# The load stage of a hybrid decoder layer: two token blocks of u and q in quarters, and ScalarE's order changed

## The edit

TensorE's order in the load stage is written out anew: blocks 0 and 1, of u and of q, are computed in quarters of 128 tokens, and the other units are dealt to the tiles by a new table. ScalarE does six tiles' squares first and not nine, and the squares of the other tiles stand at other places among the evictions.

```diff
-    a = [u for b in LOAD_BL for u in units_load(b)]
-    return a[0:7] + [a[8], a[7]] + a[9:]
+    return [u for b in LOAD_BL for u in units_load(b)]
...
-        def pe_quarter(pe, n):
+        def pe_quarter(pe, x, n):
             pe.wait_ge(*due("dve_xnT", ORDER[n]))
             if n == 0:
-                w_ready(pe, "u", 0)
+                w_ready(pe, x, 0)
+            b, part = divmod(n, 4)
             for row in range(2):
-                use = ("u", row, 0)
-                if n == 0:
+                use = (x, row, b)
+                if part == 0:
                     pe_claim(pe, use)
...
-            for n in range(4):
-                pe_tile(pe, ORDER[n + 2])
-                pe_quarter(pe, n)
-            for n in range(4):
-                pe_gate(pe, ORDER[n])
+            pe_tile(pe, ORDER[2])
+            pe_tile(pe, ORDER[3])
+            pe_quarter(pe, "u", 0)
+            pe_quarter(pe, "u", 1)
+            pe_quarter(pe, "u", 2)
+            pe_tile(pe, ORDER[4])
+            pe_quarter(pe, "u", 3)
+            pe_gate(pe, ORDER[0])
+            pe_quarter(pe, "q", 0)
+            pe_quarter(pe, "q", 1)
+            pe_quarter(pe, "q", 2)
+            pe_quarter(pe, "q", 3)
+            pe_tile(pe, ORDER[5])
+            pe_quarter(pe, "u", 4)
+            pe_quarter(pe, "q", 4)
+            pe_gate(pe, ORDER[1])
+            pe_gate(pe, ORDER[2])
+            pe_gate(pe, ORDER[3])
             pe_tile(pe, ORDER[6])
+            pe_quarter(pe, "u", 5)
+            pe_quarter(pe, "q", 5)
             pe_gate(pe, ORDER[4])
-            slots = {7: (2, 3), 8: (3, 4), 9: (4, 5), 10: (5, 6), 11: (6, 8), 12: (8, 10), 13: (10, 12), 14: (12, 13), 15: (13, 14),
-                     16: (14, 15), 17: (15, 20)}
-            for n in range(7, 18):
+            pe_tile(pe, ORDER[7])
+            pe_quarter(pe, "u", 6)
+            pe_quarter(pe, "q", 6)
+            pe_gate(pe, ORDER[5])
+            pe_tile(pe, ORDER[8])
+            pe_quarter(pe, "u", 7)
+            pe_quarter(pe, "q", 7)
+            pe_gate(pe, ORDER[6])
+            slots = {9: (8, 9), 10: (9, 11), 11: (11, 12), 12: (12, 12), 13: (12, 13), 14: (13, 14), 15: (14, 15), 16: (15, 16), 17: (16, 20)}
+            for n in range(9, 18):
                 pe_tile(pe, ORDER[n])
                 a, b = slots[n]
-                for x in u[a:b - 1]:
+                for x in u[a:b]:
                     pe_block(pe, x)
-                if n == 17:
-                    pe_gate(pe, ORDER[16])
-                    pe_gate(pe, ORDER[17])
-                else:
+                    if n == 17 and x == u[a]:
+                        pe_gate(pe, ORDER[16])
+                        pe_gate(pe, ORDER[17])
+                if n < 17:
                     pe_gate(pe, ORDER[n - 2])
-                    if n == 16:
-                        pe_gate(pe, ORDER[15])
-                pe_block(pe, u[b - 1])
+                if n == 16:
+                    pe_gate(pe, ORDER[15])
...
-            for n in range(9):
+            for n in range(6):
                 act_tile(act, ORDER[n])
             u = units_all_load()
-            behind = {1: 9, 2: 10, 3: 11, 4: 12, 5: 13, 7: 14, 9: 15, 11: 16, 12: 17}
+            behind = {1: (6, 8), 3: (8, 14), 7: (14, 16), 8: (16, 17), 10: (17, 18)}
             for i in range(20):
                 act_unit(act, u[i])
                 if i in behind:
-                    act_tile(act, ORDER[behind[i]])
+                    for n in range(*behind[i]):
+                        act_tile(act, ORDER[n])
```

More of the change, by code:

```diff
@@ L663, in pe_gate @@
                 ins.then_inc(*tick("pe_gate"))
-        def pe_quarter(pe, n):
+        def pe_quarter(pe, x, n):
             pe.wait_ge(*due("dve_xnT", ORDER[n]))
             if n == 0:
-                w_ready(pe, "u", 0)
+                w_ready(pe, x, 0)
+            b, part = divmod(n, 4)
             for row in range(2):
-                use = ("u", row, 0)
-                if n == 0:
+                use = (x, row, b)
+                if part == 0:
                     pe_claim(pe, use)
-                wt = wslot[W_SLOT[("u", 0)]]
+                wt = wslot[W_SLOT[(x, 0)]]
                 for k in range(8):
-                    ins = pe.matmul(out=ps[:, bank_of[use], 128 * n:128 * n + 128], lhsT=wt[:, k, 128 * row:128 * row + 128],
+                    ins = pe.matmul(out=ps[:, bank_of[use], 128 * part:128 * part + 128], lhsT=wt[:, k, 128 * row:128 * row + 128],
                                     rhs=xnT[:, k, 128 * n:128 * n + 128], start=(k == 0), stop=(k == 7))
-                if n == 3:
-                    ins.then_inc(*tick("pe_u", row, 0))
+                if part == 3:
+                    ins.then_inc(*tick(f"pe_{x}", row, b))
         def pe_block(pe, use):
```

## The program it belongs to

```
xn   = rms_norm(h, norm_w)                       # (B, T, 1024)
proj = xn @ w_in                                 # 7176 columns
u_a, z_a, q, k, v, o, z_b, i_pre, f_pre = split(proj)
# pooling branch: trailing means of u_a, per-group map, times silu(z_a)
# mLSTM branch: q, k, v chunk by chunk, gates from i_pre, f_pre, times sigmoid(o) and silu(z_b)
y    = concat([y_a, y_b]) @ w_out
out  = rms_norm(h + y, normf_w)                  # and the states
```

## Where the time went without the edit

| | |
|---|---|
| time, median of 3 runs | 691.27 us (691.08 to 691.35) |
| the profiled execution's own time | 691.22 us |
| its span, slowest core (core 3) | 689.6 us |
| spans of the 8 cores | 685.2 to 689.6 us |
| TensorE (PE) busy | 659.8 us, 96% |
| VectorE (DVE) busy | 408.3 us, 59% |
| ScalarE (ACT) busy | 297.4 us, 43% |
| chain that ended last | PE 91%, DMA 5%, issue 1%, DVE 1%, ACT 1% |
| TensorE waiting for tiles (line 651), 0 to 70 us | 16.0 us in 4 waits, the longest 9.3 us |
| TensorE waiting for u's weights | 2.1 us, once |
| GpSimd issues the load of wg, the gate weights | 6.76 us after the span's start |

### Profiler output for the unedited kernel

The page is one execution under the profiler, slowest core; times in us unless marked ns, Lnnn a source line. Parts: engine busy times, 40 slices in busy tenths (PEclk is TensorE's granted clock), DMA queues, the critical chain, the costliest instruction groups (busy, mean ns, idle before and its releaser), DMA issues.

```text
span 689.6 us, 16146 instructions; the slowest of 8 cores (685.2 to 689.6 us)
## 1 busy us (share of the span) xinstructions
PE 659.8 (96%) x4673; PEld 386.9 (56%) x4673; DVE 408.3 (59%) x931; ACT 297.4 (43%) x627; POOL 210.1 (30%) x404
## 2 busy tenths in 40 slices
PE   1799999999999999999999999999999989999995
PEld 1665544444444566766567666667657645555542
DVE  3573635548357466666666566566664557666753
ACT  3563542333423355555555555555555423333321
POOL 2241000000000245443444443444444424333221
PEclk9999999999999999999999999999999999999999
DMA  8999315015012134353466433475435975766552
GB/s 208 297 221 149 49 32 91 18 22 86 17 33 77 31 78 106 120 129 103 99 139 148 118 103 98 94 162 119 130 93 111 183 190 196 232 192 207 166 183 92
DMA packets 51108, 84.86 MB, mean 123 GB/s; under 512 B 4142, under 2 KB 39346, under 8 KB 51010
## 3 DMA queue, kind: packets, MB, share of 16 engines
q1 hardware_dynamic: 45554, 64.41, 31.1%
q0 software_dynamic: 5472, 19.42, 18.6%
HBM read 75.83 MB, written 27.85 MB: 150 GB/s over the span
## 4 chain that ended last, share of the span: by engine, by line
PE 91%; DMA 5%; issue 1%; DVE 1%; ACT 1%; SPq 0%; DVEq 0%; POOL 0%; POOLq 0%; ACTq 0%
PE ps L833 49%; PE ps L1495 16%; PE ps L1175 7%; DMA yT<-xp 3%; PE ps L866 2%; PE ps L1373 2%; PE ps L1311 2%; PE ps L1302 2%; PE ps L853 2%; DMA C_sample<-reg_a 2%; PE ps L1179 1%; PE ps L1209 1%; PE ps L1456 1%; PE ps L1299 1%; PE ps L651 1%; DMA xnT<-xp 1%
## 5 line engine op out<-in xcount | busy, mean ns | idle before, releaser
L833 PE MATMUL ps<-xnT,wslot 128*128 128x512 bf16 (+2 forms) x1712 | 362.8, 361 | 0.5 <-issue 0.4
L833 PEld LDWEIGHTS ps<-xnT,wslot 128*128 128x128 bf16 x1712 | 156.5, 98 | 155.6 <-issue 1.7
L1495 PE MATMUL ps<-wslot,yT 128*128 128x512 bf16 x544 | 121.9, 379 | 1.7 <-DVE xnT L1511 1.7
L1430 POOL TENSOR_TENSOR stt<-stt,mhalf 128x1 f32<-128x1 f32 x68 | 38.9, 572 | 220.9 <-DVE stt L1423 220.9
L1495 PEld LDWEIGHTS ps<-wslot,yT 128*128 128x128 bf16 x544 | 52.4, 98 | 60.0 <-issue 2.1
L1466 DVE SCALAR_TENSOR_TENSOR yT<-ps,mh,yT 128x128 bf16<-128x128 bf16 x136 | 41.3, 345 | 72.6 <-PE ps L1456 72.6
L1261 POOL TENSOR_SCALAR reg_g<-reg_a,Wf 128x256 bf16<-128x256 bf16 x64 | 66.5, 1039 | 4.1 <-ACT reg_a L1195 3.4
L1175 PE MATMUL ps<-wslot,xnT 128*128 128x256 bf16 x464 | 60.1, 272 | 0.0
L556 POOL DMA_DIRECT2D wslot<-wi x28 | 16.3, 585 | 126.4 <-PE ps L878 68.1
L1175 PEld LDWEIGHTS ps<-wslot,xnT 128*128 128x128 bf16 x464 | 45.0, 98 | 15.8
L1060 DVE TENSOR_TENSOR_SCAN yT<-reg_a 128x2448 f32<-128x2448 f32 x6 | 31.5, 5258 | 31.5 <-ACT reg_a L947 31.2
(11 more groups left out here) (193 smaller groups left out, 882.7 us busy)
## 6 DMA issues: line engine op xcount, KB each, us to landing
wslot<-wi POOLq DMA_DIRECT2D x28, 512.0 KB, 8.9
reg_a<-sC SPq DMA_DIRECT2D x52, 256.0 KB, 3.6
C_sample<-reg_a SPq DMA_DIRECT2D x52, 256.0 KB, 2.4
yT<-xp SPq DMA_DIRECT2D x16, 512.0 KB, 12.8
xnT<-xp SPq DMA_DIRECT2D x16, 512.0 KB, 5.3
y_prompt<-xnT SPq DMA_DIRECT2D x16, 512.0 KB, 5.6
wslot<-wo POOLq DMA_DIRECT2D x8, 512.0 KB, 9.6
reg_j<-sC SPq DMA_DIRECT2D x12, 256.0 KB, 4.6
```

The source lines that it names most:

```text
L833: ins = pe.matmul(out=ps[:, bank, 0:n], lhsT=wt[:, k, f0:f0 + 128], rhs=xnT[:, k, c0:c0 + n], start=(k == 0), stop=(k == 7))
L1430: pool.tensor_tensor(out=s[:, 11:12], in0=s[:, 10:11], in1=mhalf[:, :], op=ALU.pow).then_inc(*tick("pool_pow", i))
L1495: ins = pe.matmul(out=ps[:, bank, :], lhsT=yT[:, ic, c0:c0 + 128], rhs=wt[:, o0:o0 + 512], start=(ic == 0), stop=(ic == 15))
```

## Timing with the edit

Slower: a run takes 1.4% more time than it did.

The changed kernel took 700.79 us (median of 4 runs) beside 691.31 us for the kernel before on the same chip: a ratio of 1.0135, 95% interval 1.0117 to 1.0154. It is 9.5 us slower. One of the four runs of the changed kernel took 786.78 us, with one die at a lower clock; the ratio leaves it out.

The account below looks back on a forecast made before the run. It took TensorE as the bound after the load stage; 5.1 us saved against 5.9 us added gave +0.8 us, of which it kept 0.5. It predicted 691.8 us, range 689.0 to 693.8 us.

Parts of the forecast that it names:

- The bound: After the load stage TensorE bounds (chain of waits 91% PE); the stage's gain or loss reaches the end almost whole.
- The saving: Ahead of tile 5's transposes: 3.8 us of idle time and about 1.3 us of low clock saved, 5.1 us.
- The gate weights: First tile's gate matmuls, now ahead of the q quarters, wait about 0.9 us for their weights.
- The waits at tiles 9, 13 and 17: TensorE idles for VectorE in the load stage: 0.4 us behind tile 9, 3.3 us near 13, 1.3 us behind 17.
- The sum: Load stage: 5.1 us saved against 5.9 us added gives +0.8 us, 0.5 kept: no measurable change.
- The strongest way to be slower: Clock still low when the q quarters run: their 3.5 us become some 5.5, tile 5's transposes slip, time 693.8 us.

## Afterwards

### Why the prediction was wrong

**The main cause.** The load stage has 18 tiles of tokens; block 2 of the matmuls on weights needs tiles 10 to 13, block 3 tiles 14 to 17. The change puts block 2's first unit right behind the transposes of its own last tile, 13, and block 3's right behind tile 17, and deals the short units between so that nothing covers VectorE's scaling. TensorE then waits for VectorE 5.84 us in the median of the cores where it waited for nothing at these tiles before, and clock is lost on top (granted 0.55 from 48 to 58 us on the slowest core). Moving the units behind tiles 9 to 16 one tile later, and nothing else, brought the time from 700.79 to 694.10 us, 6.7 of the 9.5 us; covering tile 17 alone brought it to 698.28 us. The kernel before takes 691.3 us.

**The bound: right.** The prediction said that after the load stage TensorE is the bound and that what the stage loses reaches the end. On the slowest cores the stage ends 9.98 us later and the span is 9.4 us longer.

**The saving: right in the idle time, wrong in the clock.** It counted 3.8 us of idle ahead of tile 5 and 1.3 us of low clock as saved. The early waits fell from 3.83 us to 0.76 us on the slowest cores, and from 3.07 us to 0 in the median. But the low clock was counted only as a saving, and read from the slowest core, where the rows it names show 0.58 us of the 1.3 (1.64 against 1.06 us for 16 matmuls). Before the change the clock fell on three of the eight cores, between 25 and 33 us (granted 0.79 over these 8 us on cores 0, 3 and 7). In the changed kernel it falls on all eight, later: first between 39 and 40 us on cores 0, 1 and 4, between 46 and 51 us on cores 2, 5, 6 and 7, at 64 us on core 3. On its slowest core the granted clock is 0.55 from 48 to 58 us where it was 1.00, and a block that takes 1.89 us takes 3.57 us. It fell behind idle time of both kinds: on this core shortly behind 2.43 us in which TensorE waited for nothing that the profile shows, on cores 0 and 1 behind 2.11 us of the same kind and again behind the waits of 2.43 and 2.44 us at tile 13. Here the work behind the 2.43 us (from 45.3 to 47.75 us) began at the full clock: it was 1.00 up to 48 us, 0.97 from 48 to 49 us and 0.50 from 49 to 50 us. Idle time as long did not always take clock away: core 3 stayed at 1.00 behind 2.66 and 2.43 us.

**The gate weights: right in size on half of the cores.** It gave 0.9 us of waiting for the gate weights ahead of q's block 0 in quarters. Four cores wait 0.55 to 1.50 us, the slowest and three others do not.

**The waits at tiles 9, 13 and 17: right in size.** It gave 0.4, 3.3 and 1.3 us, 5.0 in all; the slowest core shows 0.76, 2.82 (0.81 and 2.01) and 1.69 us, 5.27 in all. For the second it gave two reasons, VectorE's pace of 1.79 us a tile with too little work beside it, and block 2's first unit right behind tile 13. The placement was the larger: with the units one tile later the same VectorE work left 1.16 us in the median.

**The sum: this step failed.** It set 5.1 us saved against 5.9 us added and ended at "+0.8 us, of which I keep 0.5"; measured were 9.5 us. Two terms were missing. The first is the low clock behind the new idle time, where the prediction had only a saving of 1.3 us. On eight cores the stage ends 9.0 us later in the median; the idle time grew by 6.5 us (3.07 to 9.57), and the 2.5 us left are more time of work, most of it, I estimate, at the low clock: on the slowest core 7.17 us of work ran between 48 and 58 us at 0.55, which makes about 3.2 us. The second is a further idle time that the prediction did not have at all: stretches, 3.58 us in the median, in which TensorE stands still in the middle of a row of matmuls that wait for nothing; before the change the median was 0 and the most 0.39 us. In the kernel with the units one tile later, taking four weight loads out of the way emptied the DMA engines from 42 to 50 us on its slowest core (share 0.02 and 0.01 for 1.06), and the stretch near 46 us, 4.40 us on that core, went from six of eight cores. The order of before with only the matmuls made small took 694.27 us, 3.2 us more than before, though its stretches were 0.50 us in the median and 2.43 us on its slowest core: how the 3.2 us divide was not settled. On the slowest core alone a third thing adds to the 9.98 us: its first matmul on weights starts at 19.45 us and not at 17.30 us, as tile 3's transposes now stand ahead of it; in the median of the cores it starts at the same time.

**The strongest way to be slower: the wrong place.** It gave 693.8 us for a low clock under q's block 0 in quarters. On the slowest core these ran at the full clock (64 matmuls in 3.73 us, granted 1.00 from 26 to 30 us); the low clock came some 20 us later.

**What stays open.** With the late waits for VectorE gone on six of eight cores (block 1 of q whole and later, the other units one tile later), 693.58 us was reached, still 2.5 us over before, and no variant beat the kernel before. With only the early part of the change (the hole ahead of tile 5 filled with q's block 0, block 1 in whole units) the kernel took 694.41 us, as the waits for VectorE returned at tiles 7 and 8; it kept ScalarE's new order, which is therefore not the main cause. What ScalarE's new order costs by itself was not measured. The stretch near 38 us was not tested with idle DMA engines, as the tiles themselves are being loaded then.

### What to carry to other kernels

When work is pulled ahead to fill a hole, ask what covers the producer at the places it came from, and never let a consumer of a tile stand right behind the step that feeds its producer: moving the units one tile later, so that another tile's transposes or an older unit stand between, was worth 6.7 us here. Where the trace shows a low clock behind an idle stretch of TensorE, price the stretch at more than its length, by what a block takes behind it: 3.57 us here where it takes 1.89 at the full clock. Cutting matmuls into small ones adds instructions for the same columns, here 144 matmuls and 3.2 us; where the DMA share is near 1.0, as here (1.01 from 28 to 48 us), look for waits marked "issue" in the middle of a row of matmuls, and whether every core stands at the same matmul.

### What the runs showed of the hardware

The stretches without a releaser stand at fixed places of the program. Counted in the timelines from TensorE's first matmul, all eight cores of the changed kernel stand behind the 325th (1.56 to 2.66 us) and behind the 442nd (0.20 to 2.43 us), 117 matmuls and as many weight loads apart. All eight of the kernel with its units one tile later stand behind the 325th (1.84 to 2.39 us) and the 443rd (0.73 to 4.40 us). The kernel in the old order with small matmuls stands, on the cores where it does, mostly behind the 323rd (0.32 and 2.43 us) or the 444th (0.19 to 1.34 us). The DMA share of the changed kernel's slowest core was 1.01 from 28 to 48 us; with the weight loads later it was 0.02 on core 3 from 42 to 50 us, and the stretch behind the 443rd was gone there and on five other cores.

The page has a queue of the kind instruction with 44 packets and 0.72 MB before, 45 and 0.74 MB after, 16 KB each. One such packet started between 36 and 36.5 us of the changed kernel's slowest core and one between 45 and 45.5 us, and TensorE resumed at 38.75 and 47.75 us. In the stretch from 28 to 48 us there were three of them, in the same stretch before the change two (the first line is the changed kernel's):

```profile
q8 instruction: 3, 0.05, 1.1%
```

```profile
q8 instruction: 2, 0.03, 0.6%
```

This count alone proves little: the slowest core of the kernel with its units one tile later, which stands 4.40 us, also shows two.

The change adds 144 matmuls and as many weight loads (x4817 for x4673 of each on the pages), and over the whole run this queue carries one packet more. What its packets hold, no run shows. That the stretches are TensorE's instructions coming late is my guess and not shown: it rests on the fixed places of the stretches, 1.56 to 4.40 us long on the slowest cores of the two kernels, on their times beside these packets, and on the vanishing of the later one with the weight loads; no run changed the packets themselves.
